# Sparse attention of the second mixer: scores as three rounded products of split queries and keys in place of one product in full precision

## The chip, the cores and the metric

The kernel runs on one core of one Trainium2 chip. The metric is the device time of one execution in microseconds (us). A core has five engines with a queue each: TensorE (PE; its weight loads are listed apart as PEld), VectorE (DVE), ScalarE (ACT), GpSimd (POOL) and SyncE (SP), which issues the transfers. They work side by side and wait for each other through semaphores.

## What is computed

One inference step of a two-layer decoder, for a prompt of 512 tokens and 8 samples of one token. Each layer is a half-weighted SwiGLU, a token mixer and another half-weighted SwiGLU, each on a normalised x. The mixer of the first layer (nsa) has three kinds of attention; that of the second (dsa) chooses up to 128 keys for each query with an indexer and attends to those. Only the prompt's attention in the second mixer matters here. Cut to that part:

```python
def dsa_attend(q, qi, wi, qpos, ki, topk, gather_kv):
    ...
    s = jnp.einsum('btkgd,btmkd->btkgm', q, k).astype(jnp.float32) * HEAD_DIM ** -0.5
    p = masked_softmax(s, valid[:, :, None, None, :])
    return jnp.einsum('btkgm,btmkd->btkgd', p.astype(v.dtype), v)
```

There are 16 query heads of 64 columns over 4 key heads. All data is float32.

## The kernel before

The work is a chain of stages: ffn0, nsa, ffn1, ffn2, dsa, ffn3. Within a stage every engine has its own program, and a stage ends when all engines have reached its end. The large projections (`three_passes`, L165 to L168) already split both operands: ACT writes the operand rounded to float32r (the high part), DVE subtracts it from the operand (the low part), and PE sums three products of rounded numbers: high with high, high with low, low with high.

The prompt's attention of both mixers is one function, `attention` (L1147 to L1407). The mixer of the first layer calls it with two branches of keys, the second mixer with one branch (L2874). It does not gather keys: the second mixer scores all keys and adds a bias `dsa_bias`, which is large and negative where a key is not chosen. The queries `qt` and the keys `kt` lie turned, with the 64 columns of one head in partitions 0 to 63 and those of another head in partitions 64 to 127. So a **pair** of heads is worked on together, one in each half of the partitions (`par` 0 and 1), and the second mixer has 8 pairs (`s` or `p` = 0 to 7). A pair has four **blocks** of 128 queries (`i` = 0 to 3), which see 128, 256, 384 and 512 keys, since later keys are masked. A unit of work is `m` = 4s + i, 32 in all. For each unit and each half:

- PE makes the scores (`scores(m)`, L1238): one matmul in full float32 precision, over 64 partitions, into one of two buffers `s_ps`. The profile shows two records for each such matmul, so four for the two halves.
- DVE adds the bias, keeps the negated sum and its smallest value (`maximum(m)`, L1362).
- ACT takes the exponential and its sum (`exp(m)`, L1319). DVE takes the reciprocal (`weigh(m)`, L1368). POOL scales the probabilities (L1225).
- PE turns them, 128x128 at a time, into one of two buffers `t_ps` (`turn(m)`, L1256); DVE copies them out (`copy(m)`, L1381), but the block i = 1 is copied by ACT (`copy(s)`, L1328).
- PE multiplies the turned probabilities with the values (`values(s, kc)`, L1283), and DVE and ACT each copy half of the result to `dsa_ot` (`output(p)`, L1386 and L1335), two pairs later.

The order on each engine is written out by hand, in loops over `m`. PE's loop has the scores two units ahead of the rest:

```python
            for m in range(M + 1):
                s, i = m // 4, m % 4
                if m + 2 < M:
                    scores(m + 2)
                if m >= 1:
                    turn(m - 1)
```

So around the end of a pair PE has: scores of the 512-key block, turn of block 0, scores of the next pair's 128-key block, turn of block 1, values, scores of the next 256-key block, turn of block 2 in two groups, values, scores of 384, turn of block 3, values, and scores of 512 again. DVE's loop has, at i = 1: `weigh`, `maximum` of the 512-key block, `copy` of block 0, `output`; at i = 2: `weigh`, `maximum` of the next pair's 128-key block; and so on. For 17 units from m = 4 on DVE also does one small instruction on the side that chooses keys for the samples (`aside`, L2864 and L2866). The stage begins with 64 small matmuls on PE that only keep it busy (`warm_up`, L1285, L175), and SP loads cache pages for the samples meanwhile.

After the prompt's attention come the samples' attention, the output projection and ffn3.

Of the kernel before, what the change touches and what calls it, by code (L numbers as in the profile page):

```python
# [1145 lines left out]

def attention(e, name, qt, branches, compressed, ot, prefetch, aside=None, prepare=None):  # L1147

# [9 lines left out]
    with ExitStack() as ctx:  # L1158
# [3 lines left out]
        def ps(n, shape):  # L1162
# [11 lines left out]
            "dve_copied", "pv_done", "o_read_act", "o_read_dve")  # L1174
        masks_set, = e.sig("masks_set")
        block = ctx.enter_context(nc.Block())

        def groups_of(i):  # L1180
# [133 lines left out]
        def _(act):  # L1314
# [17 lines left out]
            def output(p):  # L1332
# [3 lines left out]
                   .then_inc(o_act.sem, 1)  # L1336

            exp(0)
# [13 lines left out]
        def _(dve):  # L1352
# [30 lines left out]
            def output(p):  # L1383
# [3 lines left out]
                   .then_inc(o_dve.sem, 1)  # L1387

            maximum(0)
            maximum(1)  # L1390
            for m in range(M + 1):
                s, i = m // 4, m % 4
                if m < M:
                    weigh(m)
                if m + 2 < M:
                    maximum(m + 2)
                if aside is not None:
                    aside(dve, m)
                if m >= 1 and i != 2:
                    copy(m - 1)  # L1400
                if i == 1 and s >= 2 and (s - 1) % nb == 0:
                    output((s - 1) // nb - 1)
            for p in range((S - 2) // nb, 8):
                output(p)
    for s, n in ((masks_set, 2 * masked), (s_ready, M), (max_done, 2 * M), (p_ready, 2 * M), (weight_done, 2 * M), (scaled, 2 * M), (t_ready, 6 * S),
                 (act_copied, S), (dve_copied, 5 * S), (pv_done, S), (o_act, 8), (o_dve, 8)):
        s.base += n  # L1407
# [198 lines left out]
def compress(e, z, cached, kc_t, vc_prompt, vc_sample, gates, g_bh, qt_raw, qs_raw, probs, k_cols, stores):  # L1606
# [7 lines left out]
    with ExitStack() as ctx:  # L1614
# [3 lines left out]
        def psb(n, shape=(P, 512)):  # L1618
# [16 lines left out]
        q_rot, k_rot, raw_turned, raw_act, raw_dve = e.sig("q_rotated", "k_rotated", "raw_turned", "raw_read_act", "raw_read_dve")  # L1635
        step, st_ready, st_act, st_dve, s_ready, e_done = e.sig("ca_step", "ca_scores_by_head", "ca_scores_read_act",
                                                                "ca_scores_read_dve", "ca_scores", "ca_exp_done")
        zeroed, keys_spread, raw_spread = e.sig("ca_keys_zeroed", "ca_keys_spread", "sample_q_spread")
        raw_jobs = [(lambda t, j=j: z[:, t, j * P:(j + 1) * P], qt_raw[:, j, :], SCALE) for j in range(8)]
        STEPS_TO_SHIFTED = 3  # L1640
        block = ctx.enter_context(nc.Block())
# [121 lines left out]
        def _(dve):  # L1763
# [45 lines left out]
            for c in range(2):  # L1809
                r = r_sb[:, :, 8 * c:8 * c + 8].rearrange("p i (g a) -> p i a g", a=2)  # L1810
                for par in range(2):
                    ins = dve.tensor_tensor(r[:, :, par, :], r[:, :, par, :],
                                            gates[:, 0:4, 24 * c + 12 * par:24 * c + 12 * par + 12:3], ALU.mult)
                chain(ins)
            hidden_bias(1)
            dve.tensor_tensor(probs[:, :, :, :], probs[:, :, :, :], r_sb[:, :, :].unsqueeze(3).to_broadcast(wide), ALU.mult)
# [3 lines left out]
    q_rot.base += 4  # L1820
    k_rot.base += 8


# [434 lines left out]
def dsa_front(e, z, qt, kt, bias, s_s):  # L2258
# [25 lines left out]
    with ExitStack() as ctx:  # L2284
        def sb(n, shape, dt=F32):
# [19 lines left out]
        wi_done, s_ready, relu_done, weighed, first_summed, summed, score_done, step = e.sig(  # L2305
            "df_wi_done", "df_scores", "df_relu_done", "df_weighed", "df_first_summed", "df_summed", "df_score_done", "df_step")
        pages_in, w_ready, w_done, qz_done, sample_ready, sample_relu, k_turned = e.sig(
# [535 lines left out]
def dsa(e):  # L2843
    nc = e.nc
    with ExitStack() as mix:
# [8 lines left out]
        def choose_sample(dve, m):  # L2854
# [10 lines left out]
            else:  # L2865
# [10 lines left out]
                      e, sp, rows, lambda i, page: e.cache_dsa_kv[0, ds(page, 1)].rearrange("o p c k d -> (o p) (c k d)"),  # L2876
                      landed, 0, 16, e.table), choose_sample, lambda pool: spread_queries(Chain(pool, qs_spread), pool, qs, qt))
        samples(e, "sdsa", qs, [SampleBranch(rows, landed, kt[:, :, TP:T], z[0:TS, 4, 1280:1536], None, bias_s)], None,
# [130 lines left out]
```

## Time and profile before

| | |
|---|---|
| median of 3 runs | 2308.1 us (2301.49 to 2310.66) |
| the profiled execution, own time | 2304.31 us |
| its span | 2302.5 us |
| mean granted PE clock of the span | 0.989 of full speed |
| PE busy | 2228.7 us, 97% |
| DVE busy | 1068.2 us, 46% |
| ACT busy | 767.4 us, 33% |
| POOL busy | 324.5 us, 14% |
| the warm-up matmuls in the second mixer's attention (L175) | 1743.8 to 1749.9 us |
| the second mixer's prompt attention: first and last scores matmul start | 1749.9 and 1817.7 us |

The span is the time from the first to the last instruction that the profiler saw; the execution's own time has some 2 us around it. Busy time counts an instruction from its start to its end; matmuls overlap, so what a matmul occupies is read from the start of one to the start of the next. The granted clock is the share of 2.4 GHz at which PE was let run: 1.00 is 2.4 GHz, 0.50 is 1.2 GHz.

### The profile page before, as it was taken

What the parts mean: (1) busy time and instruction counts of PE and PEld (TensorE: products, weight loads), DVE (VectorE), ACT (ScalarE), POOL (GpSimd) and SP (SyncE); (2) the same over time, 40 slices, a digit from 0 to 9 for tenths busy, and PEclk for the clock granted to TensorE, in tenths of its full rate; (3) what the DMA queues carried; (4) which work ended last, traced back from release to release, by engine and by line L of the source; (5) the groups of instructions that cost most, each with busy time, mean ns of one, the idle gap of its engine ahead of it and who ended that gap; (6) DMA issues with size and microseconds to landing.
All of it is one profiled execution on the core that took longest, in us unless ns stands there. A gap on an engine that the chain in (4) does not pass through costs nothing. (4 is left out here: it accounts for less than half of the span.)

```text
span 2302.5 us, 42625 instructions
## 1 busy us (share of the span) xinstructions
PE 2228.7 (97%) x17060; PEld 2020.4 (88%) x17060; DVE 1068.2 (46%) x1897; ACT 767.4 (33%) x1253; POOL 324.5 (14%) x411
## 2 busy tenths in 40 slices
PE   8999999999999899999999999999998899999999
PEld 8999999778544799999999999999664489999998
DVE  5433444444676554334444433443575635433442
ACT  4221222343565332212223222222445423222222
POOL 0000003002454110000030000003274320000002
PEclk9999999999999999999999999999999989999999
DMA  4332332335500223323323332332213022332332
GB/s 135 93 98 86 91 98 73 122 112 169 177 1 21 64 82 91 103 80 91 100 74 96 91 103 82 90 98 72 69 57 102 1 74 82 91 99 84 91 99 75
DMA packets 328217, 202.56 MB, mean 88 GB/s; under 512 B 11666, under 2 KB 308042, under 8 KB 328058
## 3 DMA queue, kind: packets, MB, share of 16 engines
q1 hardware_dynamic: 328122, 201.29, 29.6%
q8 instruction: 61, 1.00, 0.2%
q14 instruction: 34, 0.28, 0.0%
HBM read 194.74 MB, written 10.70 MB: 89 GB/s over the span
## 5 line engine op out<-in xcount | busy, mean ns | idle before, releaser
L161 DVE TENSOR_TENSOR w_lo<-w_stage,w_hi 128x1024 fp32r<-128x1024 f32 (+1 forms) x268 | 357.8, 1335 | 824.4 <-ACT w_hi L154 824.3
L154 ACT ACTIVATE w_hi<-w_stage 128x1024 fp32r<-128x1024 f32 (+1 forms) x278 | 314.0, 1130 | 739.3 <-PE y_ps L168 338.4
L166 PE MATMUL gate_ps<-h_hi,w_hi 128*128 128x260 f32 x1408 | 400.0, 284 | 12.2 <-DVE h_lo L190 7.5
L167 PE MATMUL gate_ps<-h_lo,w_hi 128*128 128x260 f32 x1408 | 399.0, 283 | 0.0
L166 PE MATMUL up_ps<-h_hi,w_hi 128*128 128x260 f32 x1408 | 398.5, 283 | 0.0
L168 PE MATMUL gate_ps<-h_hi,w_lo 128*128 128x260 f32 x1408 | 398.2, 283 | 0.0
L166 PE MATMUL y_ps<-a_hi,w_hi 128*128 128x260 f32 x1408 | 398.0, 283 | 0.0
L167 PE MATMUL up_ps<-h_lo,w_hi 128*128 128x260 f32 x1408 | 397.7, 282 | 0.0
L167 PE MATMUL y_ps<-a_lo,w_hi 128*128 128x260 f32 x1408 | 397.5, 282 | 0.0
L168 PE MATMUL y_ps<-a_hi,w_lo 128*128 128x260 f32 x1408 | 397.5, 282 | 0.0
L168 PE MATMUL up_ps<-h_hi,w_lo 128*128 128x260 f32 x1408 | 397.0, 282 | 0.0
L166 PEld LDWEIGHTS gate_ps<-h_hi,w_hi 128*128 128x128 f32 x1408 | 266.0, 189 | 13.8 <-issue 5.8
L208 POOL TENSOR_TENSOR sq<-x 128x520 f32<-128x520 f32 x47 | 54.9, 1169 | 1572.0 <-DVE x L691 1454.3
L167 PEld LDWEIGHTS gate_ps<-h_lo,w_hi 128*128 128x128 f32 x1408 | 266.8, 189 | 0.0
L168 PEld LDWEIGHTS gate_ps<-h_hi,w_lo 128*128 128x128 f32 x1408 | 266.7, 189 | 0.0
L167 PEld LDWEIGHTS up_ps<-h_lo,w_hi 128*128 128x128 f32 x1408 | 265.4, 188 | 0.1
L168 PEld LDWEIGHTS up_ps<-h_hi,w_lo 128*128 128x128 f32 x1408 | 265.4, 188 | 0.0
L166 PEld LDWEIGHTS y_ps<-a_hi,w_hi 128*128 128x128 f32 x1408 | 265.3, 188 | 0.0
L167 PEld LDWEIGHTS y_ps<-a_lo,w_hi 128*128 128x128 f32 x1408 | 264.8, 188 | 0.0
L168 PEld LDWEIGHTS y_ps<-a_hi,w_lo 128*128 128x128 f32 x1408 | 264.8, 188 | 0.0
L166 PEld LDWEIGHTS up_ps<-h_hi,w_hi 128*128 128x128 f32 x1408 | 264.6, 188 | 0.1
L597 ACT ACTIVATE a_hi<-act_t 128x520 f32 (+1 forms) x88 | 56.3, 639 | 241.2 <-DVE act_t L672 241.2
(451 smaller groups left out, 3083.9 us busy)
## 6 DMA issues: line engine op xcount, KB each, us to landing
w_stage<-w_ffn_in SPq DMA_DIRECT2D x176, 512.0 KB, 3.7
w_stage<-w_ffn_out SPq DMA_DIRECT2D x64, 704.0 KB, 4.4
w_stage<-w_nsa_in SPq DMA_DIRECT2D x20, 512.0 KB, 3.6
w_stage<-w_dsa_in SPq DMA_DIRECT2D x16, 512.0 KB, 3.5
nsa_cmp_pages<-cache_nsa_cmp SPq DMA_DIRECT2D x16, 256.0 KB, 3.4
w_stage<-w_nsa_out SPq DMA_DIRECT2D x8, 512.0 KB, 3.6
w_stage<-w_dsa_out SPq DMA_DIRECT2D x8, 512.0 KB, 3.6
nsa_win_s<-state_nsa_win SPq DMA_DIRECT2D x1, 4080.0 KB
```

Of the source, the lines that this page charges most:

```text
L154: act.activation(e.w_hi[slot][:, 0:cols], e.w_stage[slot][:, 0:cols], ACT.Copy).then_inc(e.hi_done, 1)
L161: dve.tensor_tensor(e.w_lo[slot][:, 0:cols], e.w_stage[slot][:, 0:cols], e.w_hi[slot][:, 0:cols].bitcast(F32), ALU.subtract).then_inc(e.lo ...
L166: pe.matmul(out, w_hi, x_hi, start=first, stop=False)
L167: pe.matmul(out, w_hi, x_lo, start=False, stop=False)
L168: return pe.matmul(out, w_lo, x_hi, start=False, stop=last)
L208: pool.tensor_tensor(e.sq[:, :], e.x[:, i, :], e.x[:, i, :], ALU.mult).then_inc(e.sq_done, 1)
L597: act.activation(a_hi[:, j, :] if isinstance(j, int) else a_hi[:, ds(j, 1), :], act_t[:, :, :], ACT.Copy).then_inc(e.a_hi_done, 1)
```

## The change

`attention` gets a switch `split`, which only the second mixer's call sets. With it, ACT rounds the keys and each pair's queries to float32r (`high_keys`, `high_queries`), DVE subtracts to get the low parts (`low_keys`, `low_queries`), and `scores` makes three matmuls of rounded numbers for each half. The keys have one set of tiles; the queries have two, used in turn by even and odd pairs. The queries of pair s + 1 are split while pair s is worked on: on ACT at i = 1 ahead of `exp` of the 512-key block, on DVE at i = 2 ahead of `weigh`. The second half of the keys (pairs 4 to 7 use it) is split at m = 6 on ACT and m = 7 on DVE. Some semaphores are merged elsewhere, which moves no instruction.

```diff
+        if split:
+            k_hi, k_lo = ([sb(f"k_{n}{b}", [P, 2, TP], FR) for b in range(nb)] for n in ("hi", "lo"))
+            q_hi, q_lo = ([sb(f"q_{n}{i}", [P, TP], FR) for i in range(2)] for n in ("hi", "lo"))
...
-                for par in range(2):
-                    rows = slice(par * HD, (par + 1) * HD)
-                    mm = pe.matmul(bank[:, par, 0:width], qt[rows, p, i * P:(i + 1) * P], branches[b].kt[rows, p // 4, 0:width],
-                                   start=True, stop=True)
+                if split and i == 0:
+                    low_done.wait(pe, max(keys_at(b, p // 4), queries_at(p)))
+                at, c = slice(i * P, (i + 1) * P), p // 4
+                if split:
+                    terms = ((q_hi[p % 2][:, at], k_hi[b][:, c, 0:width]), (q_hi[p % 2][:, at], k_lo[b][:, c, 0:width]),
+                             (q_lo[p % 2][:, at], k_hi[b][:, c, 0:width]))
+                else:
+                    terms = ((qt[:, p, at], branches[b].kt[:, c, 0:width]),)
+                for n, (q, k) in enumerate(terms):
+                    for par in range(2):
+                        rows = slice(par * HD, (par + 1) * HD)
+                        mm = pe.matmul(bank[:, par, 0:width], q[rows, :], k[rows, :], start=n == 0, stop=n == len(terms) - 1)
...
+            def high_queries(p):
+                if p >= 2:
+
+                    s_ready.wait(act, 4 * nb * (p - 1))
+                act.activation(q_hi[p % 2][:, :], qt[:, p, 0:TP], ACT.Copy).then_inc(high_done.sem, 1)
...
+                if split and i == 1 and s % nb == 0 and s // nb < 7:
+                    high_queries(s // nb + 1)
+                if split and m == 6:
+                    high_keys(1)
                 if m + 2 < M:
                     exp(m + 2)
...
+            def low_queries(p):
+                high_done.wait(dve, queries_at(p))
+                if p >= 2:
+
+                    s_ready.wait(dve, 4 * nb * (p - 1))
+                dve.tensor_tensor(q_lo[p % 2][:, :], qt[:, p, 0:TP], q_hi[p % 2][:, :].bitcast(F32), ALU.subtract).then_inc(low_done.sem, 1)
...
+            if split:
+                low_queries(0)
+                low_keys(0)
             maximum(0)
             maximum(1)
             for m in range(M + 1):
                 s, i = m // 4, m % 4
+                if split and i == 2 and s % nb == 0 and s // nb < 7:
+                    low_queries(s // nb + 1)
+                if split and m == 7:
+                    low_keys(1)
                 if m < M:
                     weigh(m)
```

How it moves instructions is seen at two places. The first is PE at the turn from one pair to the next, in a later pair of the second mixer's attention; `dsa_att_s_ps` holds scores, `dsa_att_t_ps` turned probabilities, and a plain `128x512` row is the second half's matmul. Before:

```order
L1238 MATMUL dsa_att_s_ps<-dsa_kt,dsa_qt 128x512 [waits max_done]
L1238 MATMUL dsa_att_s_ps<-dsa_kt,dsa_qt 128x512
L1256 MATMUL dsa_att_t_ps<-const,dsa_att_p 128x128 [waits probs_scaled,dve_copied]
L1256 MATMUL dsa_att_t_ps<-const,dsa_att_p 128x128
L1238 MATMUL dsa_att_s_ps<-dsa_kt,dsa_qt 128x128 [waits max_done]
L1238 MATMUL dsa_att_s_ps<-dsa_kt,dsa_qt 128x128
```

With the change:

```order
L1256 MATMUL dsa_att_s_ps<-dsa_att_k_hi,dsa_att_q_hi 128x512 [waits max_done]
L1256 MATMUL dsa_att_s_ps<-dsa_att_k_hi,dsa_att_q_hi 128x512
L1256 MATMUL dsa_att_s_ps<-dsa_att_k_lo,dsa_att_q_hi 128x512 x2
L1256 MATMUL dsa_att_s_ps<-dsa_att_k_hi,dsa_att_q_lo 128x512 x2
L1273 MATMUL dsa_att_t_ps<-const,dsa_att_p 128x128 [waits probs_scaled,dve_copied]
L1273 MATMUL dsa_att_t_ps<-const,dsa_att_p 128x128
L1256 MATMUL dsa_att_s_ps<-dsa_att_k_hi,dsa_att_q_hi 128x128 [waits att_low_done,max_done]
L1256 MATMUL dsa_att_s_ps<-dsa_att_k_hi,dsa_att_q_hi 128x128
L1256 MATMUL dsa_att_s_ps<-dsa_att_k_lo,dsa_att_q_hi 128x128 x2
L1256 MATMUL dsa_att_s_ps<-dsa_att_k_hi,dsa_att_q_lo 128x128 x2
```

Two matmuls have become six, and the first scores of the next pair now wait for `att_low_done` as well, which DVE signals.

The second place is DVE at the same turn; `ISA` rows are `maximum`, the `COPY` rows `copy` and `output`. Before:

```order
L1362 ISA dsa_att_p,dsa_att_neg_max<-dsa_att_s_ps,dsa_bias 128x512 [waits probs_turned]
L1362 ISA dsa_att_neg_max 128x1
L1381 COPY dsa_att_pt<-dsa_att_t_ps 128x2x128 [waits probs_turned,pv_done]
L1386 COPY dsa_ot<-dsa_att_o_ps 64x512 [waits pv_done]
L1368 RECIPROCAL dsa_att_weight<-dsa_att_sums 128x1 [waits probs_ready] x2
L1362 ISA dsa_att_p,dsa_att_neg_max<-dsa_att_s_ps,dsa_bias 128x128 [waits probs_turned,scores_ready]
```

With the change:

```order
L1395 ISA dsa_att_p,dsa_att_neg_max<-dsa_att_s_ps,dsa_bias 128x512 [waits probs_turned]
L1395 ISA dsa_att_neg_max 128x1
L1414 COPY dsa_att_pt<-dsa_att_t_ps 128x2x128 [waits probs_turned,pv_done]
L1419 COPY dsa_ot<-dsa_att_o_ps 64x512 [waits pv_done]
L1427 TENSOR_TENSOR dsa_att_q_lo<-dsa_qt,dsa_att_q_hi 128x512 [waits scores_ready,att_high_done]
L1401 RECIPROCAL dsa_att_weight<-dsa_att_sums 128x1 [waits probs_ready] x2
L1395 ISA dsa_att_p,dsa_att_neg_max<-dsa_att_s_ps,dsa_bias 128x128 [waits probs_turned,scores_ready]
```

The subtraction that makes the next pair's low queries stands behind the maxima of the 512-key block and both copies.

## Rows read from the trace of the kernel before

The windows of Rows 1 run from the start of one pair's 512-key scores to that of the next: the first is pair 2, the second pair 6, and the sum is over pairs 0 to 6.

**Rows 1.** Windows: us; busy (count) of PE, PEld, DVE, ACT, POOL; PEclk; DMA share; GB/s.

```profile
1768.48:1778.32 9.84, 8.65 (x55) 4.18 (x53) 8.62 (x37) 5.71 (x20) 4.15 (x8) 1.00 0.01 3
...
1807.70:1817.16 9.46, 8.65 (x54) 4.18 (x53) 7.40 (x31) 5.71 (x20) 4.15 (x8) 1.00 0.00 1
sum 65.44, PE 57.85 PEld 28.34 DVE 55.93 ACT 40.80 POOL 29.77; mean PE 8.26 PEld 4.05 DVE 7.99 ACT 5.83 POOL 4.25
```

**Rows 2.** Timeline of PE, pairs 6 and 7: start, length, line, operation, count [idle before].

```profile
1807.70 1.13 PE L1238 MATMUL dsa_att_s_ps<-dsa_kt,dsa_qt 64*128 64x512 f32 x4
1808.77 0.44 PE L1256 MATMUL dsa_att_t_ps<-const,dsa_att_p 128*128 128x128 f32 x2
1809.13 0.49 PE L1238 MATMUL dsa_att_s_ps<-dsa_kt,dsa_qt 64*128 64x128 f32 x4
1809.71 0.63 PE L1256 MATMUL dsa_att_t_ps<-const,dsa_att_p 128*128 128x128 f32 x4
1810.26 1.08 PE L1283 MATMUL dsa_att_o_ps<-dsa_att_pt,dsa_z 128*64 128x512 f32 x4
1811.27 0.70 PE L1238 MATMUL dsa_att_s_ps<-dsa_kt,dsa_qt 64*128 64x256 f32 x4
1812.15 0.52 PE L1256 MATMUL dsa_att_t_ps<-const,dsa_att_p 128*128 128x128 f32 x3 [0.17 <-POOL dsa_att_p L1225]
1813.22 0.55 PE L1256 MATMUL dsa_att_t_ps<-const,dsa_att_p 128*128 128x128 f32 x3 [0.55 <-ACT dsa_att_pt L1328]
1813.69 1.08 PE L1283 MATMUL dsa_att_o_ps<-dsa_att_pt,dsa_z 128*64 128x384 f32 x8
1814.71 0.92 PE L1238 MATMUL dsa_att_s_ps<-dsa_kt,dsa_qt 64*128 64x384 f32 x4
1815.56 1.09 PE L1256 MATMUL dsa_att_t_ps<-const,dsa_att_p 128*128 128x128 f32 x8
```

**Rows 3.** Timeline of DVE in the same stretch.

```profile
1808.88 0.69 DVE L1362 CUSTOM_DVE_ANT_0 dsa_att_p<-dsa_att_s_ps,dsa_bias 128x512 f32<-128x512 f32 x1 [0.29 <-PE dsa_att_s_ps L1238]
...
1810.11 0.42 DVE L1381 COPY dsa_att_pt<-dsa_att_t_ps 128x256 f32<-128x256 f32 x1
1810.56 0.69 DVE L1386 COPY dsa_ot<-dsa_att_o_ps 64x512 f32<-64x512 f32 x1
1811.17 0.21 DVE L1368 RECIPROCAL dsa_att_weight<-dsa_att_sums 128x1 f32<-128x1 f32 x2
1811.41 0.29 DVE L1362 CUSTOM_DVE_ANT_0 dsa_att_p<-dsa_att_s_ps,dsa_bias 128x128 f32<-128x128 f32 x1
```

**Rows 4.** Timeline of PE in the second mixer's projection: float32r rounds beside full precision.

```profile
1678.49 0.50 PE L166 MATMUL dsa_z_ps<-w_hi,h_hi 128*128 128x512 f32 x1
1678.83 0.40 PE L167 MATMUL dsa_z_ps<-w_lo,h_hi 128*128 128x512 f32 x1
...
1681.15 0.40 PE L168 MATMUL dsa_z_ps<-w_hi,h_lo 128*128 128x512 f32 x1
1681.47 1.13 PE L2522 MATMUL dsa_pair_ps<-dsa_ki_t,dsa_qi_t 64*128 64x512 f32 x4
```

**Rows 5.** Lines L1477, L1459 and L2866: durations ns min/median/max, first and last start.

```profile
L1477 DVE TENSOR_TENSOR dsa_ot_lo<-dsa_ot,dsa_ot_hi x8: 690/691/700, 1852.2 to 1856.4; 128x520 fp32r<-128x520 f32 x8
...
L1459 ACT ACTIVATE dsa_ot_hi<-dsa_ot x8: 617/620/637, 1851.5 to 1855.2; 128x520 fp32r<-128x520 f32 x8
...
L2866 DVE MATCH_REPLACE8 dsa_is_s<-dsa_is_top,dsa_is_s x8: 399/400/400, 1762.0 to 1794.0; 8x257 f32<-8x257 f32 x8
```

**Rows 6.** Timeline of PE after two breaks, in the first and second mixer.

```profile
775.07 0.36 PE L166 MATMUL nsa_y_ps<-nsa_ot_hi,w_hi 128*128 128x260 f32 x1 [2.58 <-DVE nsa_ot_lo L1477]
...
1624.33 0.63 PE L2498 MATMUL dsa_x_ps<-const,dsa_is_rows 128*64 128x128 f32 x4 [2.29 <-ACT dsa_is_kt L2647]
```

**Rows 7.** Windows just after the first of these breaks; columns as in Rows 1.

```profile
776.10:779.50 3.40, 3.40 (x18) 3.40 (x17) 3.40 (x7) 2.73 (x5) 0.00 (x0) 0.50 0.31 91
779.50:783.00 3.50, 3.50 (x31) 3.50 (x30) 0.83 (x1) 0.31 (x1) 0.00 (x0) 1.00 0.37 110
```

More of the change, by code:

```diff
@@ L1144, in __init__, with attention @@
         self.kt, self.v_of, self.bias, self.gate = kt, v_of, bias, gate
-def attention(e, name, qt, branches, compressed, ot, prefetch, aside=None, prepare=None):
+def attention(e, name, qt, branches, compressed, ot, prefetch, aside=None, prepare=None, split=False):
     nc = e.nc
@@ L1174, in attention, with queries_at, keys_at @@
             "dve_copied", "pv_done", "o_read_act", "o_read_dve")
-        masks_set, = e.sig("masks_set")
+        masks_set, high_done, low_done = e.sig("masks_set", "att_high_done", "att_low_done")
+        if split:
+            k_hi, k_lo = ([sb(f"k_{n}{b}", [P, 2, TP], FR) for b in range(nb)] for n in ("hi", "lo"))
+            q_hi, q_lo = ([sb(f"q_{n}{i}", [P, TP], FR) for i in range(2)] for n in ("hi", "lo"))
         block = ctx.enter_context(nc.Block())
+        def queries_at(p):
+            return p + 1 + (p >= 1) * nb + (p >= 3) * nb
+        def keys_at(b, c):
+            return (2, 4 + nb)[c] + b
         def groups_of(i):
@@ L1336, in output, with high_keys @@
                    .then_inc(o_act.sem, 1)
+            def high_queries(p):
+                if p >= 2:
+                    s_ready.wait(act, 4 * nb * (p - 1))
+                act.activation(q_hi[p % 2][:, :], qt[:, p, 0:TP], ACT.Copy).then_inc(high_done.sem, 1)
+            def high_keys(c):
+                for b in range(nb):
+                    act.activation(k_hi[b][:, c, :], branches[b].kt[:, c, 0:TP], ACT.Copy).then_inc(high_done.sem, 1)
+            if split:
+                high_queries(0)
+                high_keys(0)
             exp(0)
@@ L1387, in output, with low_keys @@
                    .then_inc(o_dve.sem, 1)
+            def low_queries(p):
[3 more added lines that the diff above has]
+                dve.tensor_tensor(q_lo[p % 2][:, :], qt[:, p, 0:TP], q_hi[p % 2][:, :].bitcast(F32), ALU.subtract).then_inc(low_done.sem, 1)
+            def low_keys(c):
+                for b in range(nb):
+                    high_done.wait(dve, keys_at(b, c))
+                    dve.tensor_tensor(k_lo[b][:, c, :], branches[b].kt[:, c, 0:TP], k_hi[b][:, c, :].bitcast(F32), ALU.subtract)\
+                       .then_inc(low_done.sem, 1)
+            if split:
+                low_queries(0)
+                low_keys(0)
             maximum(0)
@@ L1404, in _ @@
                 output(p)
-    for s, n in ((masks_set, 2 * masked), (s_ready, M), (max_done, 2 * M), (p_ready, 2 * M), (weight_done, 2 * M), (scaled, 2 * M), (t_ready, 6 * S),
+    for s, n in ((masks_set, 2 * masked), (high_done, (8 + 2 * nb) * split), (low_done, (8 + 2 * nb) * split), (s_ready, M), (max_done, 2 * M), (p_ready, 2 * M), (weight_done, 2 * M), (scaled, 2 * M), (t_ready, 6 * S),
                  (act_copied, S), (dve_copied, 5 * S), (pv_done, S), (o_act, 8), (o_dve, 8)):
@@ L1635, in compress @@
         q_rot, k_rot, raw_turned, raw_act, raw_dve = e.sig("q_rotated", "k_rotated", "raw_turned", "raw_read_act", "raw_read_dve")
-        step, st_ready, st_act, st_dve, s_ready, e_done = e.sig("ca_step", "ca_scores_by_head", "ca_scores_read_act",
-                                                                "ca_scores_read_dve", "ca_scores", "ca_exp_done")
+        step, st_ready, st_act, st_dve, s_ready, e_done = e.sig("chain_step", "ca_scores_by_head", "ca_scores_read_act",
+                                                                "ca_scores_read_dve", "sc_scores", "sc_exp_done")
         zeroed, keys_spread, raw_spread = e.sig("ca_keys_zeroed", "ca_keys_spread", "sample_q_spread")
         raw_jobs = [(lambda t, j=j: z[:, t, j * P:(j + 1) * P], qt_raw[:, j, :], SCALE) for j in range(8)]
-        STEPS_TO_SHIFTED = 3
+        STEPS_TO_SHIFTED, STEPS = 3, 9
         block = ctx.enter_context(nc.Block())
@@ L1814, in _ @@
                 chain(ins)
+            assert chain.n == STEPS
             hidden_bias(1)
@@ L1821, in compress @@
     k_rot.base += 8
+    step.base += STEPS
+    s_ready.base += 1
+    e_done.base += 1
 def spread_queries(chain, pool, qs, q):
@@ L2305, in dsa_front @@
         wi_done, s_ready, relu_done, weighed, first_summed, summed, score_done, step = e.sig(
-            "df_wi_done", "df_scores", "df_relu_done", "df_weighed", "df_first_summed", "df_summed", "df_score_done", "df_step")
+            "df_wi_done", "df_scores", "df_relu_done", "df_weighed", "df_first_summed", "df_summed", "df_score_done", "chain_step")
         pages_in, w_ready, w_done, qz_done, sample_ready, sample_relu, k_turned = e.sig(
@@ L2876, in dsa @@
                       e, sp, rows, lambda i, page: e.cache_dsa_kv[0, ds(page, 1)].rearrange("o p c k d -> (o p) (c k d)"),
-                      landed, 0, 16, e.table), choose_sample, lambda pool: spread_queries(Chain(pool, qs_spread), pool, qs, qt))
+                      landed, 0, 16, e.table), choose_sample, lambda pool: spread_queries(Chain(pool, qs_spread), pool, qs, qt), split=True)
         samples(e, "sdsa", qs, [SampleBranch(rows, landed, kt[:, :, TP:T], z[0:TS, 4, 1280:1536], None, bias_s)], None,
```

## The prediction

> **What bounds the stage now.** I read the windows of the second mixer's attention first, from one pair's 512-key scores to the next pair's. Seven such periods take 65.44 us together; a pair takes 9.84 us while DVE also chooses keys for the samples, and 9.46 us later [rows 1]. PE is busy 8.65 us of each and DVE 7.40 to 8.62, so neither is full and the stage is held by a cycle that runs through both. The granted clock is 1.00 throughout.
>
> The timelines show the cycle. PE starts the 512-key scores at 1807.70, DVE starts its maxima at 1808.88, 1.18 later, and needs 0.45 for the copy after them, 0.61 for the output, and the reciprocals before it reaches the 128-key maxima at 1811.41 [rows 2, 3]. ACT then makes exponentials and the copy of block 1, which PE waits for at 1813.22 (idle 0.55). From there PE runs without a break to the next 512-key scores at 1817.16. The reader should see one thing above all: PE starts the **next pair's** 128-key scores at 1809.13 [rows 2], while DVE is still in the maxima of the 512-key block. That early start keeps PE at work while DVE catches up.
>
> **The new wait.** With the change the 128-key scores wait for the next pair's low queries, and on DVE that subtraction stands behind both 512-key maxima, the copy and the output. So PE has nothing between the two transposes of block 0 and DVE's end. The cycle becomes: all of PE's work of a pair, then DVE's part, with no overlap but those two transposes. Queued behind the waiting matmul on PE are the turns of blocks 1 to 3, the values and the other scores; ACT and POOL wait for those in turn.
>
> **Price of the new scores.** In the trace a full-precision pair of 512-key scores occupies PE for 1.07 us (1807.70 to 1808.77), 384 keys 0.85, 256 keys 0.63 and 128 keys about 0.40 (records of 0.70 and 0.49, less the tail of 0.06 to 0.09 by which records overlap) [rows 2]. No row shows a rounded matmul over 64 partitions. The nearest are the projection's rounds over 128 partitions: the first after full-precision work takes 0.34, ten further rounds of 512 columns take 2.32, so 0.23 each, and the last one to the next full-precision work 0.32 [rows 4]. The 0.34 shows 0.11 of weight load in the open; in the following rounds it is hidden. I take it that the two halves run beside each other as the full-precision ones do: three rounds of 512 are 0.34 + 0.23 + 0.32 = 0.89, saving 0.18. Scaled by columns, 384 keys are 0.11 + 3 x 0.17 + 0.09 = 0.71, saving 0.14, and 256 keys 0.11 + 3 x 0.12 + 0.09 = 0.56, saving 0.07. At 128 keys a round streams for less than its load, so 3 x 0.11 + 0.06 + 0.09 = 0.48, costing 0.08. That is 0.31 saved per pair. The bounds are the load in the open in every round (below), and halves that run one after the other, which adds up to 3 x 0.23 = 0.69 at 512 keys and 1.9 over a pair's 1,280 columns.
>
> The Trainium skill, TensorE: Matmul & The Clock Gate, section "The mechanism", says that a weight load overlaps with matmuls in flight only where its row group differs. The trace does not agree: the ten rounds of 0.23, all over the same full set of rows, hide their loads. By the rule the sum would be some 5 us more.
>
> **A period, worked out.** Count from the start of the 512-key scores. DVE starts at 1.18 - 0.18 = 1.00. Maxima, copy and output take 1811.17 - 1808.88 = 2.29 [rows 3]. The subtraction has no row; the same operation on 128x520 takes 0.69 [rows 5]. With 0.1 for the signal, PE starts the 128-key scores at 1.00 + 2.29 + 0.69 + 0.10 = 4.08. PE's remaining work, from starts in the timeline [rows 2], is 0.48 (scores 128), 0.55 (turn of block 1), 1.01 (values), 0.56 (scores 256), 0.42 and 0.47 (turn of block 2), 1.02 (values), 0.71 (scores 384) and 1.60 (turn of block 3 and last values, 1815.56 to 1817.16): 6.82. The period is 10.90 in place of 9.46. ACT's copy does not hold it: from DVE's 128-key maxima to PE's turn after the copy is 1813.22 - 1811.41 = 1.81, so 4.08 + 0.48 + 0.12 + 1.81 = 6.49, and PE comes there at 7.10.
>
> Pairs 5 and 6 give 2 x 10.90. Pairs 2 to 4 have one MATCH_REPLACE8 and its value load on the same DVE stretch, 0.40 + 0.07 [rows 5]: 3 x 11.37. Pair 1 has it but no output: 10.90 + 0.47 - 0.61 = 10.76. Pair 0 has neither output nor values, and there ACT's copy decides: 3.47 + 0.48 + 0.12 + 1.81 + 0.47 + 0.71 + 1.02 = 8.08. The sum is 21.80 + 34.11 + 10.76 + 8.08 = 74.75 against 65.44 [rows 1], +9.3 us. The cheaper scores before the first and after the last of these periods give back about 0.3: **+9.0 us**.
>
> **What costs nothing.** ACT's copies of queries, 0.62 each [rows 5], stand ahead of the 512-key exponentials, where ACT waits for DVE (it is busy 5.71 of 9.46 [rows 1]). The first queries and keys, 2 x 0.62 on ACT and 2 x 0.69 on DVE, lie beside PE's 64 warm-up matmuls, which take 6.1 us (table above); without that cover they would cost 2.6. The second half of the keys costs DVE 0.69 after the 128-key maxima of pair 2, where it would otherwise wait for PE until the 384-key scores; I give it nothing, at most 0.3.
>
> **The clock.** The new wait leaves PE without a matmul from the end of block 0's turn, at 0.89 + 0.44 = 1.33, to 4.08: a break of 2.75 us in pairs 5 and 6, 3.2 in pairs 2 to 4, 2.6 in pair 1 and 2.1 in pair 0. After a break of 2.58 us in the trace [rows 6] the granted clock fell to 0.50, which is 1.2 GHz [rows 7]; so it did at the others of that length or more; after one of 2.29 [rows 6] it stayed. So I expect it to fall in about five of the seven. What a fall costs: 18 matmuls in 3.40 us at 0.50 against 31 in 3.50 at 1.00 [rows 7], so 3.40 - 18 x 0.113 = 1.37 lost in one stretch. In the attention some of PE's time is weight load, and a fall may begin inside the break, so between 0.7 and 1.4 where it lasts one such stretch and twice that where it lasts two; I take 1.2, nearest the measured one. Five falls are **+6.0 us**.
>
> **Sum.** 2304.3 (the profiled execution) + 9.0 + 6.0 = 2319.3. That execution lies 3.8 below the median of the runs, so against the median it is 2308.1 + 15.0 = **2323 us**. A change under 0.5%, 11.5 us, cannot be told from none: 2296.6 and 2319.6 are the bounds.
>
> **Rivals.**
> - *The wait is there, the clock holds* (0.20). For: PE works densely for 6.8 us of each period, and one break of 2.29 passed. Against: the breaks are longer than any after which the clock stayed. 2308.1 + 9.0 = 2317, called the same.
> - *The low queries are ready in time* (0.04). If DVE's subtraction ended before PE comes to the 128-key scores, or within 0.3 us of it, there would be no break and only the 0.31 saved per pair: 2308.1 - 8 x 0.31 = 2305.6. It needs DVE to reach the subtraction 2.6 us sooner than it now reaches the place [rows 2, 3]; its order is fixed, so only a misread order would allow it.
> - *Weight loads in the open* (0.07). If each half's second and third rounds show their 0.11, three of four scores gain 2 x 0.11, 0.66 per pair, 5 us in all: 2328. For: nothing rounded over 64 partitions is in the trace. Against: the hidden loads over 128 [rows 4]. This is what the Trainium skill's rule above would bring.
> - *The halves one after the other* (0.05): 1.9 per pair, 14 us, 2337. Against: four full-precision records, two of each half, fit in 1.07.
> - *The clock stays low from break to break* (0.08). If PE's work between two breaks does not bring it back, its 6.82 + 0.89 us per pair lose 1.37 in each 3.40 of slow work: (7.7 + 3.3) / 3.40 x 1.2 would be 3.9, I take 3.3 for the part that is weight load, and 7 x 3.3 = 23 us: 2340. Against: the window behind the fall shows 1.00 again [rows 7].
>
> **How the numbers follow.** My case has 0.56, the rivals 0.44. By itself it goes from 2315 (+9.0, three falls at 0.7, less 4, by which runs of one kernel differ here) to 2330 (seven falls at 1.4, two of them double). The range is 2312 to 2338: left out are the second rival (0.04), the last (0.08), halves in turn together with many falls (0.03) and the low edge of the first rival (0.04), 0.19 in all. Slower by over 0.5%: 0.52 of my case, 0.02 of the first rival, 0.12 of the two dearer matmuls and 0.08 of the last, 0.74. Faster by over 0.5%: 0.02, half of the second rival on lucky runs. The same: 0.24.
>
> **What would show it.** In the new profile PE's 128-key scores should be preceded by idle time of 2.6 to 3.2 us, released by DVE's `q_lo` subtraction; periods should be 10.9 to 11.4 plus the cost of falls; the windows should show a clock under 1.00 in some pairs; a 512-key score should occupy PE for 0.9. I am wrong if the wait at the 128-key scores is under 1 us, if the period is near 9.5, or if six rounded matmuls take more than 1.1 us.

## The result, and the profile after

The changed kernel takes 2331.9 us (median of 4 runs, 2328.6 to 2335.2), the kernel before 2305.0 (4 runs, 2301.5 to 2310.7): ratio 1.0115, 95% interval 1.0094 to 1.0136. It is slower by 1.2%, some 27 us, where +15.0 was forecast. The profiled execution after took 2328.6 us against 2304.3, 24.3 more.

Of these 24.3 us, 24.2 lie where the cost was expected. The windows of the seven periods of the second mixer's attention, in the kernel after (pairs 0, 2, 3 and 6, and the sum of all seven; columns as in Rows 1):

```profile
1751.91:1761.23 9.32, 7.08 (x47) 5.03 (x45) 7.21 (x33) 6.91 (x24) 4.86 (x10) 0.82 0.74 229
...
1774.03:1786.97 12.94, 9.68 (x62) 5.56 (x60) 9.24 (x38) 6.34 (x21) 4.15 (x8) 0.87 0.01 3
1786.97:1800.83 13.86, 10.48 (x63) 6.06 (x62) 9.34 (x38) 6.45 (x21) 4.15 (x8) 0.75 0.00 1
...
1828.02:1841.53 13.51, 10.72 (x62) 6.30 (x60) 8.04 (x32) 6.33 (x21) 4.15 (x8) 0.75 0.01 1
sum 89.62, PE 68.72 PEld 40.57 DVE 61.03 ACT 45.74 POOL 29.77; mean PE 9.82 PEld 5.80 DVE 8.72 ACT 6.54 POOL 4.25
```

The seven take 89.62 us against 65.44 [rows 1]: +24.2. The period of pair 2 grew from 9.84 to 12.94, that of pair 6 from 9.46 to 13.51. The second thing to see is the column of the granted clock: 1.00 throughout before, 0.75 to 0.87 now, in **every** period.

PE's timeline in the kernel after, from pair 5 to pair 6 (it answers to rows 2):

```profile
1814.52 0.50 PE L1256 MATMUL dsa_att_s_ps<-dsa_att_k_hi,dsa_att_q_hi 64*128 64x512 f32 x2
...
1815.43 0.44 PE L1273 MATMUL dsa_att_t_ps<-const,dsa_att_p 128*128 128x128 f32 x2
1818.78 0.48 PE L1256 MATMUL dsa_att_s_ps<-dsa_att_k_hi,dsa_att_q_hi 64*128 64x128 f32 x2 [2.92 <-DVE dsa_att_q_lo L1427]
...
1819.62 1.11 PE L1273 MATMUL dsa_att_t_ps<-const,dsa_att_p 128*128 128x128 f32 x4
1820.66 1.98 PE L1300 MATMUL dsa_att_o_ps<-dsa_att_pt,dsa_z 128*64 128x512 f32 x4
1822.57 0.58 PE L1256 MATMUL dsa_att_s_ps<-dsa_att_k_hi,dsa_att_q_hi 64*128 64x256 f32 x2
```

The 512-key scores occupy PE for 0.91 (1814.52 to 1815.43), where they took 1.07. The next pair's 128-key scores, which used to follow the turn of block 0 at once, now come after 2.92 us without a matmul and are released by the subtraction on DVE. Behind that break (a stretch in which PE has no matmul) the work on PE is slow: the turn of block 1 takes 1.04 from start to start and the values 1.91, where rows 2 have 0.55 and 1.01.

DVE's timeline shows why PE waits so long. The kernel after, the same pair (answers to rows 3):

```profile
1815.54 0.69 DVE L1395 CUSTOM_DVE_ANT_0 dsa_att_p<-dsa_att_s_ps,dsa_bias 128x512 f32<-128x512 f32 x1
...
1816.77 0.42 DVE L1414 COPY dsa_att_pt<-dsa_att_t_ps 128x256 f32<-128x256 f32 x1
1817.22 0.69 DVE L1419 COPY dsa_ot<-dsa_att_o_ps 64x512 f32<-64x512 f32 x1
1817.94 0.69 DVE L1427 TENSOR_TENSOR dsa_att_q_lo<-dsa_qt,dsa_att_q_hi 128x512 fp32r<-128x512 f32 x1
```

From the scores' start at 1814.52, DVE takes 1.02 to begin its maxima and 2.40 until the subtraction; then come 0.69 for the subtraction and 0.15 until PE resumes, 4.26 after the scores began (forecast: 4.08).

In the list of waits of this stage the new wait stands so (us in total, times, longest):

```profile
PE dsa_att_s_ps L1256 <- DVE dsa_att_q_lo L1427: 20.7, 7, 3.4
```

Last, two windows behind the break shown above:

```profile
1817.70:1824.50 6.80, 5.72 (x26) 3.46 (x26) 2.52 (x15) 2.51 (x9) 2.50 (x4) 0.51 0.01 1
1824.60:1828.00 3.40, 3.40 (x28) 2.02 (x26) 2.47 (x9) 1.46 (x6) 0.72 (x2) 1.00 0.00 0
```

The clock fell at 1817.5, when PE still waited, and stayed at half (1.2 GHz) for 6.8 us. Such a time at half clock is called a fall here; in this stage its length is 3.4 us (a single stretch) or 6.8 (a double one). Half clock takes up 37.5 us of the stage, eleven stretches of 3.4: single in the first three pairs, double in the last four.

### The profile page after: what moved, and what is told of

The parts are those of the page before. It is cut to its first block and busy times, and to the rows that moved or that the text cites. A ratio compares the mean times of both kernels' runs of the same rounds, so it can differ in the third digit from the quotient of the medians.

```text
span 2326.7 us, 42786 instructions
## 1 busy us (share of the span) xinstructions
PE 2239.7 (96%) x17124; PEld 2033.4 (87%) x17124; DVE 1073.7 (46%) x1907; ACT 773.3 (33%) x1263; POOL 324.5 (14%) x411
## 3 DMA queue, kind: packets, MB, share of 16 engines
q8 instruction: 62, 1.02, 0.2%
```

## The experiments

Two causes lie on one another, the wait and the clock that falls in it, and the trace of the changed kernel alone can't part them. Each edit is made to the changed kernel, or to the experiment that is named.

### 1. The wait without the falls

PE works through the break: 44 bf16 matmuls, whose results the scores overwrite.

```diff
+                if split and i == 0 and p >= 1:
+                    for _ in range(44):
+                        pe.matmul(bank[:, 0, 0:P], e.ident_b[:, :], e.causal_b[:, :], start=True, stop=True)
                 if split and i == 0:
                     low_done.wait(pe, ...)
```

> The change with 44 bfloat16 matmuls of 128 columns on PE ahead of each wait for the low queries (pairs 1 to 7), results overwritten. They last about 2.5 us, so PE has no break left in the wait, and nothing else moves. Theory (wait at full clock plus falls of the clock): granted clock 1.00 from pair 1 on, periods of 10.9 to 11.5 us in place of 12.8 to 13.9, first to last 512-key scores 75 to 76 us in place of 89.6, whole kernel 9 to 10 us above the kernel before, 15 below the change. Rival (the rounded matmuls or DVE's extra work cost the time, the clock is a bystander): within 3 us of the change.

Measured: 2315.7 us over 10 runs, against 2303.6 for the kernel before (35 runs): ratio 1.0040 (95% interval 1.0023 to 1.0058). Here and below the ratio is not the quotient of the two medians, which is 1.0052 here. Windows of this kernel, pairs 3 and 6 and the sum of the seven:

```profile
1789.54:1800.96 11.42, 10.57 (x106) 7.29 (x104) 9.33 (x38) 6.45 (x21) 4.16 (x8) 1.00 0.01 2
...
1823.18:1834.01 10.83, 10.59 (x107) 7.29 (x106) 7.94 (x32) 6.34 (x21) 4.15 (x8) 1.00 0.00 0
sum 75.34, PE 71.67 PEld 50.07 DVE 60.74 ACT 45.63 POOL 29.78; mean PE 10.24 PEld 7.15 DVE 8.68 ACT 6.52 POOL 4.25
```

Its PE timeline at the same place:

```profile
1823.18 0.50 PE L1259 MATMUL dsa_att_s_ps<-dsa_att_k_hi,dsa_att_q_hi 64*128 64x512 f32 x2
...
1824.36 2.62 PE L1247 MATMUL dsa_att_s_ps<-causal_b,ident_b 128*128 128x128 bf16 x44
1827.22 0.33 PE L1259 MATMUL dsa_att_s_ps<-dsa_att_k_hi,dsa_att_q_hi 64*128 64x128 f32 x2 [0.24 <-DVE dsa_att_q_lo L1430]
```

The wait is still there and still ends last (0.24 idle behind the fillers here, up to 0.85 in pairs 2 to 4), and the clock is 1.00 in all seven periods. So this is the stage with the wait and without the falls: 75.34 us, where the working gave 74.75. The fillers themselves lengthen it by 0.3 at most: experiment 6 has fewer of them and has the same periods wherever its clock is 1.00, but for pair 0 (8.14 against 8.43), where 44 fillers outlast the wait. **The wait and the new scores cost 75.34 - 65.44 = 9.9 us, the clock 89.62 - 75.34 = 14.3 us.** So 308 matmuls done for no result save 14 us of a stage of 90. The expectation was met in the windows; by the medians the kernel is 12.1 us above the one before, where 9 to 10 were expected. By period against the kernel after: the single stretches of pairs 1 and 2 cost 1.65 each (12.80 - 11.15, 12.94 - 11.29), that of pair 0 0.9, the double ones 2.4 to 2.7.

### 2. The price of the rounded scores

The same, and the scores in full precision again; split and wait stay, and the low parts are made but not used.

```diff
-                if split:
+                if split and False:
                     terms = ((q_hi[p % 2][:, at], k_hi[b][:, c, 0:width]), ...
```

> As e1_fill, but the scores are made in full precision again from the unsplit tiles, with the split and its wait kept. It tells the price of the products alone, at full clock. Theory: rounded products save 0.31 us per pair on PE, so this is 2 to 3 us slower than e1_fill, periods 11.2 to 11.8. Rival (the halves run one after the other, or loads lie open): this is as fast as e1_fill or faster.

Measured: 2313.8 us over 10 runs, ratio 1.0040 (1.0024 to 1.0056). By the runs it can't be told from the first experiment, so the 2 to 3 us that were expected between them don't show there. The windows tell them apart; sum of the seven, and PE's timeline for the 512-key scores:

```profile
sum 76.88, PE 73.71 PEld 45.97 DVE 60.85 ACT 45.65 POOL 29.71; mean PE 10.53 PEld 6.57 DVE 8.69 ACT 6.52 POOL 4.25
```

```profile
1822.63 1.13 PE L1259 MATMUL dsa_att_s_ps<-dsa_kt,dsa_qt 64*128 64x512 f32 x4
1823.69 0.44 PE L1276 MATMUL dsa_att_t_ps<-const,dsa_att_p 128*128 128x128 f32 x2
```

Full precision costs 76.88 - 75.34 = 1.54 us more over seven pairs, so rounding saves 0.22 per pair (forecast 0.31): 0.14 to 0.22 in pairs 0 to 4, 0.3 in pairs 5 and 6. From start to start, three rounded rounds against full precision: 0.91 to 1.06 at 512 keys, 0.73 to 0.84 at 384, 0.56 to 0.64 at 256, and 0.49 to 0.42 at 128. The two rivals in which rounding costs more than full precision, loads in the open and halves in turn, fall here. How the loads hide is seen in the timeline of the weight loads, here of experiment 1:

```profile
1823.18 0.18 PEld L1259 LDWEIGHTS dsa_att_s_ps<-dsa_att_k_hi,dsa_att_q_hi 64*128 64x128 f32 x2 [0.39 <-DVE dsa_att_neg_max L1398]
1823.29 0.19 PEld L1259 LDWEIGHTS dsa_att_s_ps<-dsa_att_k_lo,dsa_att_q_hi 64*128 64x128 f32 x2
1823.52 0.19 PEld L1259 LDWEIGHTS dsa_att_s_ps<-dsa_att_k_hi,dsa_att_q_lo 64*128 64x128 f32 x2
```

The second round's loads run at 1823.29 and the third's at 1823.52, while both halves stream the round before (its records run from 1823.18 to 1823.68 and from 1823.52 to 1823.92), and round follows round after 0.24, the 0.23 of rows 4. A line of the Trainium skill, TensorE: Matmul & The Clock Gate, section "The mechanism", lets a weight load overlap only with matmuls of another row group. By that line some of a load would show in each round; the trace disagrees again, now over 64 rows, with 0.24 from round to round. The same section also names the background weight buffer as a target for which a load is pulled ahead of matmuls in flight, and that fits the trace.

### 3. The same split, placed where nobody waits

ACT rounds the next pair's queries at the first block of a pair, DVE subtracts behind that block's weighting. (The subtraction for the keys' second half stands behind the weighting too.)

```diff
-                if split and i == 1 and s % nb == 0 and s // nb < 7:
+                if split and i == 0 and s % nb == 0 and s // nb < 7:
                     high_queries(s // nb + 1)
...
-                if split and i == 2 and s % nb == 0 and s // nb < 7:
-                    low_queries(s // nb + 1)
                 if m < M:
                     weigh(m)
+                if split and i == 0 and s % nb == 0 and s // nb < 7:
+                    low_queries(s // nb + 1)
```

> The change with both halves of the query split made earlier: ACT rounds the next pair's queries at i = 0, ahead of the 384-key exponentials, DVE subtracts at i = 0 after its reciprocals, ahead of the 384-key maxima, where it idled for about 1.2 us. The products stay rounded. Theory (the cost is the place of the subtraction): the wait at the 128-key scores is gone, the clock holds, periods are 9.2 to 9.9 us, the kernel is 0 to 3 us below the one before. Rival (six rounded matmuls are dearer than four records in full precision, or DVE is the bound): periods over 10 us, 4 us or more above the kernel before.

Measured: 2311.1 us over 12 runs against 2303.6: 1.0019 (1.0003 to 1.0036). So it is not below the kernel before, as was expected, but a little above it. Windows, pairs 0, 2 and 6:

```profile
1747.76:1758.54 10.78, 7.67 (x46) 5.13 (x45) 8.52 (x37) 8.19 (x28) 5.26 (x10) 0.79 0.77 232
...
1768.18:1777.83 9.65, 8.34 (x62) 4.76 (x60) 9.30 (x38) 6.23 (x21) 4.55 (x8) 1.00 0.01 3
...
1806.54:1815.70 9.16, 8.34 (x62) 4.76 (x60) 7.43 (x31) 5.71 (x20) 4.13 (x8) 1.00 0.01 2
```

From pair 2 on the wait is gone, and the periods are 9.65 and 9.16, under the 9.84 and 9.46 of rows 1: the rounded scores are worth 0.2 to 0.3 per period once nothing waits for them. The window of pair 6 holds no subtraction (DVE 7.43, as before), that of pair 2 does. The sum is 67.94, and what is left over 65.44 sits in pair 0: 10.78, where the kernel before has 7.26. Its pairs 0 and 1:

```profile
1751.72:1758.98 7.26, 6.04 (x39) 3.27 (x37) 6.45 (x31) 6.15 (x23) 4.88 (x10) 1.00 0.79 230
1758.98:1768.48 9.50, 8.57 (x54) 4.18 (x53) 8.43 (x39) 5.91 (x21) 4.15 (x8) 1.00 0.50 160
```

In pair 0 PE broke off again, now behind DVE's maxima. PE's timeline and DVE's:

```profile
1750.96 0.33 PE L1256 MATMUL dsa_att_s_ps<-dsa_att_k_hi,dsa_att_q_hi 64*128 64x128 f32 x2 [1.78 <-DVE dsa_att_neg_max L1395]
```

```profile
1749.26 0.69 DVE L1427 TENSOR_TENSOR dsa_att_q_lo<-dsa_qt,dsa_att_q_hi 128x512 fp32r<-128x512 f32 x1 [1.34 <-ACT dsa_att_q_hi L1359]
1749.87 0.55 DVE L1395 CUSTOM_DVE_ANT_0 dsa_att_p<-dsa_att_s_ps,dsa_bias 128x384 f32<-128x384 f32 x1
```

In the first pair DVE waits for ACT's copy, with the 384-key maxima queued behind. The clock falls for 6.8 us too, though only 3.1 after this break has ended.

### 4. The early place with full-precision scores

Both edits of experiments 2 and 3, no fillers.

> As e2_early with the scores in full precision: the split is made and not used. Theory: it costs nothing where it stands, so this is within 1 us of the kernel before, and e2_early is 1 to 3 us faster than this. Rival (the split itself takes time on DVE): 3 to 5 us above the kernel before, 7 x 0.6.

Measured: 2306.9 us over 12 runs, 1.0005 (0.9988 to 1.0021). By the medians experiment 3 is 4.3 us slower than this, where it was expected to be 1 to 3 faster; the stage's windows have it 1.4 faster (67.94 against 69.36). Windows of pairs 0, 1 and 2:

```profile
1759.02:1768.10 9.08, 6.11 (x39) 3.27 (x37) 7.01 (x31) 6.94 (x24) 5.17 (x10) 1.00 0.80 233
1768.10:1779.69 11.59, 9.99 (x53) 4.60 (x53) 10.26 (x43) 7.15 (x23) 5.31 (x9) 0.85 0.37 113
1779.69:1789.53 9.84, 8.65 (x54) 4.18 (x53) 9.37 (x38) 6.22 (x21) 4.56 (x8) 1.00 0.01 3
```

Pair 2 has the 9.84 of rows 1, though DVE does one more instruction in it (9.37 busy against 8.62): from pair 2 on, the split costs nothing in its early place. In the first two pairs it does cost. Pair 0 takes 9.08 against 7.26, at a clock of 1.00 and with a break of 1.68; pair 1 takes 11.59 against 9.50, with a fall of 3.4 us behind breaks of 0.68 and 0.92. The seven sum to 69.36, 3.9 over the kernel before, about what the rival expected, but all of it in the first two pairs. Against experiment 3, rounding saves 0.19 to 0.30 in each period of pairs 2 to 6.

### 5. The second pair's split made ahead of the loop

To mend pair 0, the second pair's queries and the second half of the keys are split ahead of the loop as well, beside the warm-up matmuls. Against experiment 3 (`nb` is the number of key branches, one in the second mixer):

```diff
                 high_keys(0)
+                high_queries(1)
+                if nb == 1:
+                    high_keys(1)
...
                 low_keys(0)
+                low_queries(1)
+                if nb == 1:
+                    low_keys(1)
...
-                if split and i == 0 and s % nb == 0 and s // nb < 7:
+                if split and i == 0 and s % nb == 0 and 1 <= s // nb < 7:
```

> As e2_early, with the second pair's queries and the second half of the keys also split ahead of the loop, beside the warm-up matmuls, since e2_early still showed a break of 1.78 us before the second pair's 128-key scores, a fall of the clock and a first period of 10.8. Theory: no break, no fall in the stage, first period 7.0 to 7.4, seven periods 63 to 65 us (65.4 before), kernel 0 to 3 us below the one before. Rival (the added work ahead of the loop outlasts the warm-up): the stage starts its first scores later, by up to 1.5 us, and the sum is no better than before.

Measured: 2310.4 us over 12 runs against 2306.4 for the kernel before, measured beside it (17 runs): 1.0002 (0.9985 to 1.0018). Pair 0 is mended, at 7.13, and the first 512-key scores come 8.03 us after the start of the warm-up (7.93 before), so the added work ahead of the loop is covered. But the seven periods sum to 66.41, where 63 to 65 and no fall were expected. Window of pair 1, and PE's timeline at its start:

```profile
1766.49:1778.04 11.55, 9.73 (x62) 5.40 (x62) 9.57 (x41) 6.57 (x22) 4.82 (x9) 0.85 0.44 134
```

```profile
1768.42 0.44 PE L1273 MATMUL dsa_att_t_ps<-const,dsa_att_p 128*128 128x128 f32 x2 [0.95 <-DVE dsa_att_pt L1417]
...
1770.20 1.02 PE L1273 MATMUL dsa_att_t_ps<-const,dsa_att_p 128*128 128x128 f32 x4 [0.87 <-POOL dsa_att_p L1234]
```

No break is over 1 us, yet two of 0.95 and 0.87 within 1.8 us were followed by half clock for 3.4 us.

### 6. Shorter breaks: sixteen fillers

Experiment 1 with 16 matmuls in place of 44, which leaves breaks of 1.2 to 2.4 us.

> As e1_fill with 16 filler matmuls in place of 44, so 0.9 us of each wait is filled and a break of 1.3 to 2.4 us is left. It asks which breaks the clock stands. If a break has to be near 2.6 us for a fall (as in the trace before): no fall, seven periods 75 to 77 us. If shorter ones do too where PE was lightly used: falls in some pairs, each adding 1.3 to 2.6 us, 78 to 85 us.

Measured in one execution: 2326.6 us, the seven periods 79.62. The breaks are 1.20, 1.93, 2.29, 2.40, 2.28, 1.93 and 1.81; the clock fell after 2.29, 2.40 and 1.81 and held after the other four. Windows of pairs 3 and 4 (breaks 2.40 and 2.28), then PE's timeline, the ends of the breaks in pairs 4 and 6:

```profile
1792.90:1805.81 12.91, 10.51 (x78) 6.62 (x76) 9.33 (x38) 6.44 (x21) 4.18 (x8) 0.87 0.01 2
1805.81:1817.11 11.30, 9.02 (x80) 5.73 (x78) 9.24 (x38) 6.34 (x21) 4.17 (x8) 1.00 0.01 1
```

```profile
1810.32 0.33 PE L1259 MATMUL dsa_att_s_ps<-dsa_att_k_hi,dsa_att_q_hi 64*128 64x128 f32 x2 [2.28 <-DVE dsa_att_q_lo L1430]
...
1832.08 0.33 PE L1259 MATMUL dsa_att_s_ps<-dsa_att_k_hi,dsa_att_q_hi 64*128 64x128 f32 x2 [1.81 <-DVE dsa_att_q_lo L1430]
```

The periods without a fall equal those of experiment 1 (11.30 and 11.28 in pair 4), those with one are 1.5 longer (12.91 and 11.42 in pair 3). Of two breaks as alike as 2.29 and 2.28 one brings a fall and one does not: the length of a break alone doesn't decide at these lengths. Pairs 2 and 4 have the same work (11.29 and 11.28 in experiment 1); what else decides isn't shown.

### 7. The subtraction ahead of the output copy

```diff
                     copy(m - 1)
+                if split and i == 1 and s % nb == 0 and s // nb < 7:
+                    low_queries(s // nb + 1)
                 if i == 1 and s >= 2 and (s - 1) % nb == 0:
```

The old call at i = 2 goes.

> The change with DVE's subtraction moved ahead of the output copy (still behind the 512-key maxima and the copy of block 0). Theory: the wait at the 128-key scores is shorter by the output's 0.61 us, so breaks of 2.2 to 2.7 us; at full clock a period would be 10.3 in late pairs, and with falls in most pairs the seven periods take 80 to 86 us. Rival (the subtraction's place does not matter): 89 to 90 us as in the change.

Measured in one execution: 2324.4 us, the seven periods 80.41. The breaks are 2.20, 2.91, 2.56, 2.54, 2.55, 2.07, 2.07, shorter by 0.70 to 0.85, the copy, where there is one (pairs 2 to 6). Windows of pairs 4 and 6:

```profile
1800.86:1814.45 13.59, 11.04 (x62) 6.40 (x60) 9.24 (x38) 6.34 (x21) 4.15 (x8) 0.75 0.01 1
...
1826.19:1836.38 10.19, 8.12 (x62) 4.81 (x60) 7.94 (x32) 6.33 (x21) 4.12 (x8) 1.00 0.01 2
```

Pair 6, without a fall and without fillers, takes 10.19, against 10.83 in experiment 1 with the subtraction behind the copy: the 0.6 of the copy, at the same clock. Pairs 2 and 4 have breaks of 2.56 and 2.55 and differ by 13.59 - 10.66 = 2.9 us, which is the clock alone: 6.8 us low in one, none in the other.

### 8. The best version

Experiment 5, and 14 bf16 fillers ahead of the turn of block 1 in the first two pairs, where two of the short breaks were.

```diff
+                    if split and m in (1, 5):
+                        for _ in range(14):
+                            pe.matmul(t_ps[g % 2][:, 0:P], e.ident_b[:, :], e.causal_b[:, :], start=True, stop=True)
                     scaled.wait(pe, 2 * m + pars[-1] + 1)
```

> As e6_prologue with 14 filler matmuls (about 0.8 us) on PE ahead of the turn of block 1 in the first two pairs, where e6_prologue still idled for 0.44 and 0.87 us and the clock fell once (second period 11.55). Theory (that fall is all that kept e6_prologue from its gain): granted clock 1.00 from the end of the warm-up on, second period 9.2 to 9.8, seven periods 63.5 to 64.8 us against 65.4 before, and the kernel 1 to 2 us below the one before, less than these rounds can tell. Rival (the early split costs something else in the second pair): the second period stays over 10.5 at clock 1.00.

Measured: 2306.0 us over 12 runs, against 2310.0 for the kernel before, measured beside it (17 runs): 0.9984 (0.9967 to 1.0000). Windows, pair 1 and the sum:

```profile
1756.71:1766.91 10.20, 9.18 (x77) 5.55 (x76) 9.86 (x42) 6.75 (x22) 4.79 (x9) 1.00 0.52 157
...
sum 64.84, PE 57.32 PEld 33.95 DVE 59.96 ACT 43.93 POOL 32.18; mean PE 8.19 PEld 4.85 DVE 8.57 ACT 6.28 POOL 4.60
```

The clock is 1.00 in all seven periods, and their sum, 64.84, is 0.6 below 65.44: the rounded scores are a gain in this stage, a small one. Pair 1 missed the 9.2 to 9.8 that were expected of it: at a clock of 1.00 it takes 10.20, against 9.50 before. DVE is busy for 9.86 of these 10.20 us (8.43 of 9.50 before), which points to DVE's added work as what holds the pair, though no run tests it; the fillers only keep PE occupied meanwhile. In the whole kernel the version is at best a little faster than before, at an interval whose end is 1; the 4.0 us between the medians are far more than the 0.6 of the stage.

The first mixer's attention has the same scores; no run here rounds them.

## Why the prediction was right in direction and short in size

**What bounds the stage, and the new wait: right.** The place and the releaser (DVE's subtraction behind maxima, copy and output) are as forecast, and so are the shortest and the longest breaks. Measured 2.21, 2.92, 3.26, 3.38, 3.26, 2.92 and 2.79 us for pairs 0 to 6, forecast 2.1, 2.6, 3.2 three times and 2.75 twice. Pair 1 is the one that stands out: there DVE begins its maxima 1.71 after the scores (experiment 1, 1767.10 to 1768.81), not 1.00, since it is still busy with copies and the selection for the samples.

**A period worked out: right.** Forecast at full clock 10.90 and 11.37; experiment 1 has 10.83 and 10.94 for pairs 6 and 5, 11.28 to 11.42 for pairs 2 to 4. The sum, 74.75, came out at 75.34. Of the 0.6 between them 0.35 is pair 0 (8.43 against 8.08, of which 0.29 are fillers, since experiment 6 has 8.14) and 0.39 pair 1 (11.15 against 10.76, DVE's late start). The 0.3 that cheaper scores were to give back outside these periods isn't seen: the whole span grew by 24.2, as much as the seven periods.

**The price of the new scores: right in kind, 0.09 too good per pair.** 0.91, 0.73, 0.56 and 0.49 against the forecast 0.89, 0.71, 0.56 and 0.48, so the halves do run beside each other. Against full precision (1.06, 0.84, 0.64 and 0.42) that saves 0.27 of PE's time per pair; not all of it reaches the period in pairs 0 to 4. In the rival of halves in turn a sum is off: 0.69 at 512 columns is 1.7 over 1,280, not 1.9; nothing hangs on it.

**What costs nothing: right for the changed kernel.** From the start of the warm-up to the first 512-key scores it takes 8.04 us (7.93 before), so the first splits are covered, and the sum without falls leaves under 0.6 for everything else. It is right for the place and not for the split as such: made early, it costs nothing from pair 2 on and 3.9 us in the first two pairs, the fall in pair 1 included (experiment 4).

**The clock: this term failed.** "Five falls are +6.0 us" stood for five of seven pairs with one stretch each. Measured: a fall in all seven, and double stretches in four, eleven in all, 14.3 us. The price of a stretch held: 14.3 / 11 = 1.30 where I took 1.2. What failed is the count. I had written that a fall may begin inside the break and last two stretches, and gave that case no weight in the sum. I had also read from rows 6 that breaks near 2.3 us pass, and pair 0's 2.21 did not. With four doubles of seven the term would have been 11 x 1.2 = 13.2, and the change 9.0 + 13.2 = 22.2, against 24.2 in the traces and 26.9 in the medians. Those 2.7 us more are not in the stage: the profiled execution of the changed kernel lies 3.3 below its median, that of the kernel before 0.7. The forecast also started from a median of 2308.1, which a fourth run brought to 2305.0; that 2330 would have lain so near the measured 2331.9 would have been in part luck.

Whether a fall is single or double goes with when it begins. In the changed kernel the clock fell 0.5 to 1.3 us after PE had resumed in pairs 0 to 2, and came back 3.4 later; in pairs 3 to 6 it fell 1.0 to 1.6 us before PE resumed, and came back 6.8 later. In this stage the other kernels follow it: the three falls in experiment 6 and the ones in experiments 4 and 5 begin while PE works and last 3.4; the one in experiment 3 begins at 1754.0, in a break that ends at 1754.55, and lasts 6.8; of the five in experiment 7 one begins 0.24 before PE resumes and is the one of 6.8. That is a pattern of this stage, not a cause shown, and elsewhere it doesn't hold: in the kernel before, a fall at 578.1 begins while PE works and lasts 6.8, and one at 1841.1 lasts 17.1. Why the falls of the last four pairs come early and those of the first three late stays open.

**The rivals.** "The clock holds" fell: all seven fell. "Low queries ready in time" fell in the changed kernel, and experiment 3 is what it describes, with the gain it named (0.31) in pairs 5 and 6 and less in pairs 2 to 4 (0.19). Loads in the open and halves in turn fell with experiment 2. "The clock stays low from break to break", at 2340, is nearest in size for the four late pairs, half of whose time is at half clock, but its mechanism isn't what happened: the clock does come back, before the next break.

## What to carry to other kernels

An operand that is prepared one step ahead must be ready when the **earliest** consumer used to start, not when the step itself begins: look for the instruction that runs early and keeps the engine busy, and put the preparation ahead of the slot in which it runs. And price a new break of PE twice, once for its length and once for the clock behind it, which here cost more (14.3 us) than the wait and the new scores (9.9). In this stage every break of 2.79 us or more was followed by a fall, and of thirteen between 1.81 and 2.56 eight were. Count the whole stretch of half clock, which here was twice as long where the fall came while PE still waited.

## What the runs showed of the hardware that I had not expected

- **Breaks shorter than any that had been looked at cost clock.** By length: after 2.79 us and more the clock fell every time (seven breaks), after 2.54 to 2.56 twice in three, after 2.40 once in one, after 2.28 and 2.29 once in two, after 2.20 and 2.21 both times, after 2.07 once in two, after 1.93 never in two, after 1.81 once in one. Breaks of 1.78 (experiment 3) and 1.68 (experiment 4) had no fall within 3 us of their end. It also fell behind two short breaks close to one another (0.95 and 0.87 in experiment 5, 0.68 and 0.92 in experiment 4). The reading of rows 6, that a break of 2.29 passes, came from one case, and the kernel before already had falls with no break of 1.5 us ahead of them, at 578.1 (behind 0.88 and 1.43) and at 745.4 (behind 1.05 and 0.35):

```profile
745.40:748.80 3.40, 3.19 (x14) 2.79 (x15) 1.27 (x5) 1.81 (x6) 0.00 (x0) 0.50 0.97 286
```

- **Half clock made PE's work take 1.7 to 1.9 times as long in the rows shown here.** The turn of block 1 took 1.04 against 0.55, the values 1.91 against 1.01, the 128-key scores 0.84 against 0.49 (rounded, at full clock in experiment 1).
- **Fillers in a break cost next to nothing.** 44 bf16 matmuls of 128 columns take 2.62 us, 0.060 each, and with them the stage is 14.3 us faster. Where they are fewer the periods at full clock are the same within 0.02, but in pair 0.
- **One kernel's executions spread over some 13 us** (2300.4 to 2313.4 in 35 runs of the kernel before), more than any difference between experiments 3, 4, 5 and 8. In the traces the periods of kernels that do the same in them agree within a few hundredths of a us where the clock is 1.00 (experiments 1 and 6, experiment 4 and the kernel before), so in such a kernel the windows of the stage say more than the medians.
